# Opening of a two-block transformer kernel: two modulation chunks summed on TensorE, loads in a new order, bias products moved to two boundaries

## The chip, the cores and the metric

The kernel runs on one core of a Trainium2 chip, in one launch. The metric is device time in microseconds (us) of one execution. Three timed runs of the kernel before took 1763.45, 1764.44 and 1763.58 us; the median is 1763.58.

## The reference, cut to what matters

One sequence of 256 tokens with 1024 channels passes a first block of two layers and then a second block. Each layer of the first block has three sublayers, and each sublayer is modulated by a vector that depends on a conditioning vector `c` alone:

```python
c_act = jax.nn.silu(c)
for i in range(2):
    mod = c_act @ mod_w[i] + mod_b[i]                  # 1024 x 9216
    sh1, sc1, g1, sh2, sc2, g2, sh3, sc3, g3 = jnp.split(mod, 9, axis=-1)
    h = modulate(rmsnorm(x, norm_g[i, 0]), sh1, sc1)   # h * (1 + sc1) + sh1
    x = x + 0.5 * g1 * swiglu(h, ffn_w13[i, 0], ffn_w2[i, 0])
    h = modulate(rmsnorm(x, norm_g[i, 1]), sh2, sc2)
    x = x + g2 * (pool_ssd_mixer(h, ...) if i == 0 else mla_mixer(h, ...))
    h = modulate(rmsnorm(x, norm_g[i, 2]), sh3, sc3)
    x = x + 0.5 * g3 * swiglu(h, ffn_w13[i, 1], ffn_w2[i, 1])
```

The second block has an attention over compressed keys whose scores get a bias that depends on distance only: `rel_bias[t5_bucket(dist)]`, 32 buckets by 16 heads. All inputs and outputs are float32.

## The kernel before, in words

**Weights.** All matrices but `mod_w` come as a stream of 512 KB blocks through a ring of six places (`raw`). SyncE issues the loads, ScalarE rounds each block to a high part (`split_hi`, L189), VectorE subtracts to get the low part (`split_lo`, L195), and TensorE multiplies in three products per tile (`triple`, L829). SyncE refills a place when its low part is done.

**Modulation.** `mod_w` comes in 36 chunks of 512 columns, each as two halves of 1 MB on ScalarE's DMA queue (`mod_load`, L332). A half holds four tiles of 128 rows. VectorE multiplies the eight tiles of a chunk by `c_act`, one scalar per partition, and adds them up (`mod_products`, L355 for the first, L358 for seven more). That leaves a sum over eight tiles that still has to be summed over 128 partitions: TensorE does it with a product by ones (`mod_turn`, L368: four float32 products, each two weight loads in the trace). Chunks 0 to 3 hold the shift and scale of the first sublayer, so they stand ahead of everything; the other 32 are worked in during the feed-forward blocks.

**Opening.** ScalarE issues chunks 0 to 2, waits for the columns and constants on POOL's queue (`first_in`), and computes `cact` (L419). SyncE loads blocks 0 and 1 at once and the rest after chunk 3 has landed. POOL issues columns (with `c` in them), constants, one-hots, `x`, rows and positions, then sums lanes (L307, L310) and later loads `small`. VectorE goes through chunks 0 and 1, the low parts of blocks 0 and 1, the normalisation of `x` (L489, after ScalarE's squares, L465, and POOL's roots, L471, L474), then chunks 2 and 3. TensorE computes the bias products meanwhile: `bias_products` forms the one-hot product that gives the u rows (L434, two float32 passes over 512 columns) and 2 x 15 products of 32 rows and 16 columns (L438), then turns of the four chunks with wide products of the identity between them (`keep_busy`, L425), whose results are not used.

**First boundary.** `turn` transposes the normalised rows on TensorE (L700). VectorE and ScalarE empty each tile with scale and shift (L721, L735), and split it (L747, L758). The transposes of tile 3 and later wait for the modulation columns, since they use the same PSUM bank. `bias_keep` (L448, L450) then copies the u rows and two bias tiles on VectorE. `ffn(0, ...)` follows: the first large products are L829, ScalarE's silu of the gate L1148, VectorE's product L1196.

**Later boundaries.** Between two sublayers VectorE adds the residual (L1319, L1322), ScalarE squares (L556), and TensorE transposes by products with a diagonal (L697), after seven `keep_busy` products in most places (`busy=7`). `norm_x` is called with them after `ffn(1, ...)` and after `ffn(2, ...)`. The first of these two also turns a late modulation chunk on TensorE (L368).

**Order.** Each engine runs its own list in order. DMA queues are SyncE's (stream), ScalarE's (modulation) and POOL's (the rest); instructions wait on semaphores with constant counts.

Of the kernel before, what the change touches and what calls it, by code (L numbers as in the profile page):

```python
# [26 lines left out]
P = 128  # L27
D = 1024
# [50 lines left out]
def build(nc, a):  # L79
    n_stream = N_BLOCKS  # L80
    ctx = ExitStack()
    with ctx:
# [92 lines left out]
        small_in, x_in, onehot_in = Count("small_weights_landed"), Count("x_landed"), Count("onehots_landed")  # L175

# [114 lines left out]

        @block.gpsimd
        def _(pool):
            for dst, src in ((cols[:, :], a["cols"]), (cst[:, :], a["const"])):
                pool.dma_start(dst, src).then_inc(first_in.sem, first_in.up(16))
            for dst, src in ((oh, a["onehot"][:, 0:512]), (ohd, a["onehot"][0:32, 512:1024]),
                             (relx[0:32, :], a["small"][0:32, SML["relb"][0]:SML["relb"][1]])):
                pool.dma_start(dst, src).then_inc(onehot_in.sem, onehot_in.up(16))
            pool.dma_start(x[:, :, :], a["x"].rearrange("(q p) d -> p q d", p=P)).then_inc(x_in.sem, x_in.up(16))
            for dst, src in ((rowv[:, :], a["rows"][0:1, :].to_broadcast([P, 48])), (posi[:, :], a["positions"])):  # L300
                pool.dma_start(dst, src).then_inc(inputs.sem, inputs.up(16))
            GE.memset(relx[32:33, :], NEG).then_inc(G.sem, G.up())
            pool.wait_ge(G.sem, G.n)
            GE.memset(st[:, 60:62], -0.5).then_inc(G.sem, G.up())
            pool.wait_ge(first_in.sem, first_in.n)
            lanes = [cs("ident", 32 * g, 32 * g + 32).unsqueeze(1).to_broadcast([P, 4, 32]) for g in range(4)]
# [4 lines left out]
            pool.wait_ge(mod_landed[1][1], 16)  # L311
            pool.dma_start(small[:, :], a["small"]).then_inc(small_in.sem, small_in.up(16))
# [11 lines left out]
        def mod_load(act, half, c, extra=0):  # L324
            if isinstance(c, int) and c < 3:
                pass
            elif isinstance(c, int) and c <= PRE:
                act.wait_ge(mod_step, max((c - 3) * 8 + 4 * half + 4, extra))
            else:
                act.wait_ge(mod_step, c * 8 + 4 * (half - 1))  # L330
# [3464 lines left out]
```

## Time and profile before

| what | value |
|---|---|
| median of three timed runs | 1763.58 us |
| profiled execution, span from first to last instruction | 1764.7 us (no time outside the span is given) |
| TensorE, products (weight loads) | 1669.9 us, 95% (1500.6 us, 85%) |
| VectorE | 1290.2 us, 73% |
| ScalarE | 933.4 us, 53% |
| POOL | 86.6 us, 5% |
| mean granted TensorE clock | 0.993 |
| DMA | 352.76 MB, 200 GB/s |

The profile gives busy shares per engine over the whole span. PE is TensorE's products, PEld its weight loads, DVE VectorE, ACT ScalarE, SP SyncE; a q behind a name is that engine's issue of a DMA. L12 is a line of the kernel before. A busy TensorE is not one at its peak, since products are pipelined; the distance between two weight loads says more. An arrow in brackets gives idle time before an instruction and what ended it.

### The profile page before, as it was taken

The numbers are of one execution on the slowest core, as the hardware profiler recorded it, in microseconds if no ns is written. First come the engines' busy times: TensorE is split into PE (matmuls) and PEld (weight loads), VectorE is DVE, ScalarE is ACT, GpSimd is POOL, SyncE is SP. The second block draws the span as 40 slices with busy tenths as digits, with TensorE's granted clock in tenths as the row PEclk, the third lists the DMA queues.
The fourth block names the chain that finished last, engine by engine and source line by source line (L and its number), as shares of the span: only waits on it lengthen the run. The fifth ranks groups of instructions, "written<-read, shape, count | busy, mean of one in ns | idle before, by whom it ended". The sixth has DMA issues, their size and how long they took to land.

```text
span 1764.7 us, 31956 instructions
## 1 busy us (share of the span) xinstructions
PE 1669.9 (95%) x11230; PEld 1500.6 (85%) x11230; DVE 1290.2 (73%) x2161; ACT 933.4 (53%) x1664; POOL 86.6 (5%) x151
## 2 busy tenths in 40 slices
PE   6899999999999999999999999999988899999998
PEld 5899989888999889998777888898976789988886
DVE  6888888768888888876566666679888565456665
ACT  1544457644444544445575555555467845555553
POOL 2000010300000100000000000000000000000000
PEclk9999999999999999999999999999999999999999
DMA  8888866757888888865433766444633155446561
GB/s 348 311 295 297 306 173 204 156 203 249 300 292 307 236 293 302 294 184 175 131 108 70 240 191 185 148 148 151 186 97 91 49 191 168 143 136 198 191 184 65
DMA packets 123657, 352.76 MB, mean 200 GB/s; under 512 B 9851, under 2 KB 52875, under 8 KB 114225
## 3 DMA queue, kind: packets, MB, share of 16 engines
q1 hardware_dynamic: 108128, 262.18, 46.4%
q10 hardware_dynamic: 12432, 78.65, 13.8%
q0 software_dynamic: 3008, 10.74, 1.9%
q8 instruction: 58, 0.95, 0.2%
q14 instruction: 31, 0.25, 0.0%
HBM read 347.31 MB, written 4.22 MB: 199 GB/s over the span
## 4 chain that ended last, share of the span: by engine, by line
PE 55%; DVE 20%; issue 11%; ACT 8%; DMA 4%; ACTq 1%; POOL 1%; DVEq 0%; POOLq 0%; SPq 0%
PE ps L829 36%; PE ps L1062 8%; PE ps L1063 4%; DVE w_lo L195 4%; DVE arena L358 4%; DVE arena L2680 2%; ACT w_hi L1116 2%; ACT w_hi L189 2%; DVE w_lo L1127 1%; DMA gate_scratch<-gcol 1%; DMA resid<-in_x 1%; DVE resid L1322 1%; DVE act_s L1196 1%; DMA grow<-gate_scratch 1%; ACTq L332 1%
## 5 line engine op out<-in xcount | busy, mean ns | idle before, releaser
L829 PE MATMUL ps<-t_both,w_hi 128*128 128x256 f32 x3952 | 725.9, 285 | 10.1 <-DVE t_both L758 5.7
L829 PEld LDWEIGHTS ps<-t_both,w_hi 128*128 128x128 f32 x3952 | 615.0, 191 | 23.5 <-issue 10.6
L829 PE MATMUL ps<-t_both,w_lo 128*128 128x256 f32 x1976 | 558.5, 283 | 1.3 <-issue 1.3
L195 DVE TENSOR_TENSOR w_lo<-raw,w_hi 128x1024 fp32r<-128x1024 f32 x240 | 288.6, 1222 | 122.6 <-ACT w_hi L189 122.4
L829 PEld LDWEIGHTS ps<-t_both,w_lo 128*128 128x128 f32 x1976 | 376.6, 191 | 0.2
L1127 DVE TENSOR_TENSOR w_lo<-raw,w_hi 128x1024 fp32r<-128x1024 f32 x258 | 313.6, 1221 | 83.0 <-ACT w_hi L1116 82.9
L1116 ACT ACTIVATE w_hi<-raw 128x1024 fp32r<-128x1024 f32 x258 | 268.8, 1053 | 120.2 <-PE ps L829 79.2
L189 ACT ACTIVATE w_hi<-raw 128x1024 fp32r<-128x1024 f32 x240 | 248.2, 1053 | 143.1 <-PE ps L829 99.6
L1062 PE MATMUL ps<-t_both,w_hi 128*128 128x512 f32 x640 | 226.7, 398 | 0.0
L829 PE MATMUL ps<-w_hi,g_hi 128*128 128x512 f32 x440 | 176.8, 402 | 14.4 <-DVE g_lo L1199 11.9
L1063 PE MATMUL ps<-t_both,w_lo 128*128 128x256 f32 x640 | 179.7, 281 | 0.0
L358 DVE SCALAR_TENSOR_TENSOR arena<-arena,cact 128x512 f32<-128x512 f32 x231 | 173.2, 750 | 5.0
L829 PE MATMUL ps<-w_lo,g_hi 128*128 128x512 f32 x440 | 173.9, 395 | 0.0
L829 PE MATMUL ps<-w_hi,g_lo 128*128 128x512 f32 x440 | 173.9, 395 | 0.0
L829 PE MATMUL ps<-w_hi,t_both 128*128 128x512 f32 (+1 forms) x544 | 157.4, 374 | 6.6 <-ACT arena L2252 1.5
L1062 PEld LDWEIGHTS ps<-t_both,w_hi 128*128 128x128 f32 x640 | 120.2, 188 | 29.7
L1063 PEld LDWEIGHTS ps<-t_both,w_lo 128*128 128x128 f32 x640 | 120.8, 189 | 0.8
L829 PEld LDWEIGHTS ps<-w_hi,g_hi 128*128 128x128 f32 x440 | 83.6, 190 | 41.2 <-DVE g_lo L1199 13.5
L829 PEld LDWEIGHTS ps<-w_hi,t_both 128*128 128x128 f32 x544 | 95.9, 189 | 25.4 <-DVE w_lo L195 3.6
L829 PE MATMUL ps<-w_lo,t_both 128*128 128x512 f32 (+1 forms) x272 | 100.2, 368 | 0.0
L829 PEld LDWEIGHTS ps<-w_lo,g_hi 128*128 128x128 f32 x440 | 83.6, 190 | 18.9
L2680 DVE SCALAR_TENSOR_TENSOR arena<-arena,cols 128x256 f32<-128x256 f32 x240 | 98.8, 473 | 0.0
(378 smaller groups left out, 1662.4 us busy)
## 6 DMA issues: line engine op xcount, KB each, us to landing
raw<-in_stream SPq DMA_DIRECT2D x498, 512.0 KB, 4.5
arena<-in_mod_w ACTq DMA_DIRECT2D x72, 1024.0 KB, 7.2
grow<-gate_scratch POOLq DMA_DIRECT2D x6, 512.0 KB, 7.7
u_scratch<-u_keep ACTq DMA_DIRECT2D x1, 3072.0 KB, 36.8
arena<-u_scratch POOLq DMA_DIRECT2D x8, 256.0 KB, 3.3
small<-in_small POOLq DMA_DIRECT2D x1, 1368.0 KB, 11.2
resid<-in_x POOLq DMA_DIRECT2D x1, 1024.0 KB, 18.9
arena<-in_mem POOLq DMA_DIRECT2D x1, 1024.0 KB, 5.4
```

The source lines that it names most:

```text
L189: E.activation(w_hi[:, s, :], raw[:, s, :], ACT.Copy).then_inc(hi_done, 1)
L195: VE.tensor_tensor(w_lo[:, s, :], raw[:, s, :], w_hi[:, s, :].bitcast(F32), ALU.subtract).then_inc(lo_done, 1)
L332: act.dma_start(mraw[pair][half], (a["mod_w"][c, half, :, :] if isinstance(c, int) else a["mod_w"][bass.ds(c, 1), half, :, :].rearrange("a ...
L358: VE.scalar_tensor_tensor(out=total, in0=w, scalar=cact[:, k:k + 1], in1=total, op0=ALU.mult, op1=ALU.add).then_inc(mod_step, 1)
L829: last = TE.matmul(out, lhs, rhs, start=start and i == 0, stop=stop and i == 2)
L1062: TE.matmul(bank[:, :], wh[:, k, :], t_both[:, :, k, :], start=k == 0, stop=False)
L1063: last = TE.matmul(bank[:, 0:L], wl[:, k, :], t_hi[:, k, :], start=False, stop=k == KT - 1)
L1116: E.activation(w_hi[:, s, :], raw[:, s, :], ACT.Copy).then_inc(hi_done, 1)
L1127: VE.tensor_tensor(w_lo[:, s, :], raw[:, s, :], w_hi[:, s, :].bitcast(F32), ALU.subtract).then_inc(lo_done, 1)
L1196: VE.tensor_tensor(act_s[:, t, L:2 * L], ps[4 + t][:, L:2 * L], act_s[:, t, 0:L], ALU.mult).then_inc(gated, 1)
L1322: VE.tensor_tensor(x[:, q, fs], x[:, q, fs], product[:, f, :], ALU.add).then_inc(V.sem, V.up())
L2680: VE.scalar_tensor_tensor(out=cv[:, tile, :], in0=cin[:, tile, k:k + L], scalar=col("dw_w", 8 * k + tile), in1=cv[:, tile, :], op0=ALU.mul ...
```

## The change

`c` has a load of its own, first on SyncE's queue, and `cact` waits for that alone. Chunks 1 and 3 no longer go through VectorE: `mod_columns` multiplies each 128 x 128 tile of the chunk, as the stationary side, by one column of `cact`, eight products into each of four columns of PSUM. VectorE keeps chunks 0 and 2. POOL holds `x`, constants, the other columns and one-hots until the first half of chunk 1 has landed; SyncE holds the stream until chunk 2 has landed; chunk 3 is issued when VectorE has read each half of chunk 0; `small` is loaded after chunk 4. The low parts of blocks 0 to 2 follow the normalisation.

In the opening TensorE now does: chunk 1, turn of chunk 0, chunk 3, turn of chunk 2, u rows (384 columns). The 30 bias products and the 14 `keep_busy` products are gone from there. The distances and the bias table are loaded again when `ffn(1, ...)` begins, and 15 bias products take the place of the seven `keep_busy` products at each of two later boundaries; ScalarE copies each result after the boundary.

```diff
+            sp.dma_start(col("c", 0, 8), a["cols"][:, COL["c"][0]:COL["c"][1]]).then_inc(c_in.sem, c_in.up(16))
             for s in range(RING):
-                if s == 2:
-                    sp.wait_ge(mod_landed[0][1], 32)
+                if s == 0:
+                    sp.wait_ge(mod_landed[2][1], 16)
                 sp.dma_start(raw[:, s, :], a["stream"][s, :, :]).then_inc(landed[s], 16)
...
             GE.memset(st[:, 60:62], -0.5).then_inc(G.sem, G.up())
+            pool.wait_ge(mod_landed[1][0], 16)
+            pool.dma_start(x[:, :, :], a["x"].rearrange("(q p) d -> p q d", p=P)).then_inc(x_in.sem, x_in.up(16))
+            for dst, src in ((cst[:, :], a["const"]), (cols[:, rest], a["cols"][:, rest])):
+                pool.dma_start(dst, src).then_inc(first_in.sem, first_in.up(16))
...
+            elif isinstance(c, int) and c == 3:
+                act.wait_ge(mod_step, 4 * half + 4)
+            elif isinstance(c, int) and c == PRE:
+                act.wait_ge(mod_cols, PRE)
...
+        def mod_columns(pe, c):
+
+            for half in range(2):
+                pe.wait_ge(mod_landed[mod_pair(c)][half], mod_landings(c))
+            for j in range(4):
+                at = 32 * (4 * c + j)
+                for k in range(KT):
+                    last = TE.matmul(ps[7][:, at:at + 1], mraw[mod_pair(c)][k // 4][:, k % 4, j * P:(j + 1) * P],
+                                     cact[:, k:k + 1], start=k == 0, stop=k == KT - 1)
+            last.then_inc(mod_cols, 1)
...
-            act.wait_ge(first_in.sem, first_in.n)
+            act.wait_ge(c_in.sem, c_in.n)
             E.activation(cact[:, :], col("c", 0, 8), ACT.Silu).then_inc(A.sem, A.up())
+            for half in range(2):
+                mod_load(act, half, 3)
...
+        def distance_load():
+
+            @block.gpsimd
+            def _(pool):
+                pool.wait_ge(V.sem, V.n)
+                pool.wait_ge(A.sem, A.n)
+                pool.wait_ge(T.sem, T.n)
+                pool.wait_ge(used, blocks["pe"])
+                for dst, src in ((ohd, a["onehot"][0:32, 512:1024]),
+                                 (relx[0:32, :], a["small"][0:32, SML["relb"][0]:SML["relb"][1]])):
+                    pool.dma_start(dst, src).then_inc(distance_in.sem, distance_in.up(16))
+
+        def bias_products(pe, q):
+
+            pe.wait_ge(distance_in.sem, distance_in.n)
+            if q:
+                pe.wait_ge(A.sem, bias_kept[q - 1])
+            for n in range(N_CMP):
+                d0 = 256 + q * P - (16 * n + 31)
+                last = TE.matmul(ps[6][:, L + n * 16:L + (n + 1) * 16], ohd[:, d0:d0 + P], relx[0:32, :], start=True, stop=True)
...
+        normalize(lambda q: x[:, q, :], lambda q: ar(XN, QT, D)[:, q, :], first_norm, landed_first=x_in, scale_after=(0, 2))
...
         @block.tensor
         def _(pe):
+            pe.wait_ge(A.sem, silu_at)
+            mod_columns(pe, 1)
             pe.wait_ge(first_in.sem, first_in.n)
-            pe.wait_ge(inputs.sem, inputs.n)
             mod_turn(pe, 0, first=True)
-            mod_turn(pe, 1, first=True)
-            keep_busy(ps[4], 8)
+            mod_columns(pe, 3)
             mod_turn(pe, 2, first=True)
-            keep_busy(ps[4], 6)
-            mod_turn(pe, 3, first=True)
+            pe.wait_ge(G.sem, 1)
+            pe.wait_ge(onehot_in.sem, onehot_in.n)
+            TE.matmul(ps[0][0:16, 0:384], relx, oh[:, 0:384], start=True, stop=True).then_inc(T.sem, T.up())
...
+            pool.wait_ge(mod_landed[1][1], 32)
+            pool.dma_start(small[:, :], a["small"]).then_inc(small_in.sem, small_in.up(16))
...
+        distance_load()
         ffn(1, FG, PRE + FG + 1, (mod_at(0, 8), 0.5), next_mod=PRE + 2 * FG + 1)
 
-        norm_x(lambda k, n: col("norm_g", 24 + k, n), (mod_at(1, 0), mod_at(1, 1)), late_mod=PRE + 2 * FG, late_load=True, busy=7)
+        norm_x(lambda k, n: col("norm_g", 24 + k, n), (mod_at(1, 0), mod_at(1, 1)), late_mod=PRE + 2 * FG, late_load=True,
+               filler=lambda pe: bias_products(pe, 0))
+        bias_keep(0)
...
-        norm_x(lambda k, n: col("norm_g", 32 + k, n), (mod_at(1, 3), mod_at(1, 4)), early=2, busy=7)
+        norm_x(lambda k, n: col("norm_g", 32 + k, n), (mod_at(1, 3), mod_at(1, 4)), early=2, filler=lambda pe: bias_products(pe, 1))
+        bias_keep(1)
```

## Rows read from the trace of the kernel before

**Rows 1.** Chain of waits, 0 to 80 us: start, length (us), what.

```profile
36.02 0.76 DVE act_s L358
...
41.61 1.09 PE ps L368 x8
```

**Rows 2.** Timeline, all engines, 0 to 70 us: start, length, engine, line, instructions.

```profile
13.41 0.49 DVE L355 TENSOR_SCALAR arena<-arena,cact 128x512 f32<-128x512 f32 x1 [13.41 <-ACT cact L419]
...
13.93 5.69 DVE L358 SCALAR_TENSOR_TENSOR arena<-arena,cact 128x512 f32<-128x512 f32 x7
...
43.41 0.56 ACT L735 ACTIVATE tmp<-ps,modc,sg 128x256 f32<-128x256 f32 x1 [2.38 <-PE ps L700]
```

**Rows 3.** Timeline of TensorE's weight loads, 42 to 46.6 us.

```profile
42.42 0.94 PEld L700 LDWEIGHTS ps<-cst,arena 128*128 128x128 f32 x8
...
46.55 0.19 PEld L829 LDWEIGHTS ps<-t_both,w_hi 128*128 128x128 f32 x1
```

**Rows 4.** Timeline of TensorE's weight loads, 14 to 43 us.

```profile
17.73 12.87 PEld L438 LDWEIGHTS ps<-arena 32*128 32x128 f32 x60 [1.69 <-issue]
...
30.64 1.78 PEld L368 LDWEIGHTS ps<-cst,arena 128*128 128x128 f32 x8
...
34.01 3.53 PEld L425 LDWEIGHTS ps<-cst 128*128 128x128 f32 x16
...
38.87 1.42 PEld L425 LDWEIGHTS ps<-cst 128*128 128x128 f32 x12
```

**Rows 5.** Two lines' weight loads: duration in ns (least, median, most), starts, forms.

```profile
L438 PEld LDWEIGHTS ps<-arena x60: 284/328/333, 17.7 to 30.3; 32*128 32x128 f32 x60
...
L425 PEld LDWEIGHTS ps<-cst x182: 186/192/337, 34.0 to 1407.2; 128*128 128x128 f32 x182
```

**Rows 6.** Windows: busy time (count) by engine, granted clock, DMA share, GB/s.

```profile
4.00:32.00 28.00, 16.05 (x69) 14.36 (x69) 17.78 (x26) 6.06 (x12) 8.36 (x14) 1.00 1.02 407
...
64.00:68.00 4.00, 4.00 (x31) 3.81 (x30) 3.33 (x4) 0.94 (x1) 0.00 (x0) 1.00 0.85 235
```

**Rows 7.** DMA: first load's us to landing; queues from 14 to 20 us.

```profile
arena<-in_mod_w ACTq DMA_DIRECT2D x1, 1024.0 KB, 7.6
...
q10 hardware_dynamic: 226, 1.63, 66.1%
...
q0 software_dynamic: 231, 0.84, 35.2%
```

**Rows 8.** Timeline of TensorE's products, 14 to 46 us: the u product.

```profile
15.95 1.86 PE L434 MATMUL ps<-arena 33*16 33x512 f32 x2 [15.95 <-DMA arena<-in_small]
```

**Rows 9.** Windows of TensorE alone around idle stretches: busy (count), granted clock.

```profile
434.14:436.58 2.44, 0.00 (x0) 1.00 0.90 290
...
437.92:441.33 3.41, 3.41 (x11) 0.50 0.84 293
...
1286.62:1289.09 2.47, 0.01 (x2) 1.00 0.00 0
...
1356.10:1362.93 6.83, 5.48 (x13) 0.50 0.27 77
```

**Rows 10.** Timeline, all engines, 53 to 55 us: the first gate.

```profile
53.10 0.70 DVE L450 COPY biasc<-ps 128x240 f32<-128x240 f32 x2
...
54.05 0.38 ACT L1148 ACTIVATE act_s<-ps 128x256 f32<-128x256 f32 x1 [1.76 <-PE ps L829]
...
54.86 0.41 DVE L1196 TENSOR_TENSOR act_s<-ps,act_s 128x256 f32<-128x256 f32 x1
```

**Rows 11.** Timeline of TensorE's weight loads at the two boundaries.

```profile
597.63 1.75 PEld L425 LDWEIGHTS ps<-cst 128*128 128x128 f32 x14
...
600.87 0.19 PEld L697 LDWEIGHTS ps<-arena,resid 128*128 128x128 f32 x1 [1.48 <-ACT arena L578]
...
802.27 1.75 PEld L425 LDWEIGHTS ps<-cst 128*128 128x128 f32 x14
...
805.80 1.86 PEld L697 LDWEIGHTS ps<-arena,resid 128*128 128x128 f32 x16 [1.78 <-ACT arena L578]
```

More of the change, by code:

```diff
@@ L290, in build @@
         relx = ar(1024, 16, parts=slice(0, 33))
+        rest = slice(COL["c"][1], NCOL)
         @block.gpsimd
         def _(pool):
[L294 to L301, printed above, removed]
             GE.memset(relx[32:33, :], NEG).then_inc(G.sem, G.up())
@@ L425, in keep_busy @@
                 TE.matmul(bank[:, 0:P], ident, ident, start=True, stop=True)
-        def bias_products():
-            @block.tensor
-            def _(pe):
-                pe.wait_ge(G.sem, 2)
-                pe.wait_ge(onehot_in.sem, onehot_in.n)
-                TE.matmul(ps[0][0:16, :], relx, oh, start=True, stop=True).then_inc(T.sem, T.up())
-                for q in range(QT):
-                    for n in range(N_CMP):
-                        d0 = 256 + q * P - (16 * n + 31)
-                        last = TE.matmul(ps[1][:, (q * 16 + n) * 16:(q * 16 + n + 1) * 16], ohd[:, d0:d0 + P],
-                                         relx[0:32, :], start=True, stop=True)
-                last.then_inc(T.sem, T.up())
-            return T.n
@@ new lines, in bias_products, with bias_keep, _ @@
+        def bias_products(pe, q):
[5 more added lines that the diff above has]
+                last = TE.matmul(ps[6][:, L + n * 16:L + (n + 1) * 16], ohd[:, d0:d0 + P], relx[0:32, :], start=True, stop=True)
+            last.then_inc(T.sem, T.up())
+            bias_at[q] = T.n
+        def bias_keep(q):
+            @block.scalar
+            def _(act):
+                act.wait_ge(T.sem, bias_at[q])
+                E.activation(biasc[:, q, 0:N_CMP, :], ps[6][:, L:L + N_CMP * 16].rearrange("p (n h) -> p n h", h=16),
+                             ACT.Copy).then_inc(A.sem, A.up())
+            bias_kept[q] = A.n
@@ L493, in build @@
         first_norm = {(q, f): V.n for q in range(QT) for f in range(2)}
-        @block.scalar
-        def _(act):
-            for h in range(2):
-                split_hi(act, h)
-            for half in range(2):
-                mod_load(act, half, 3)
-        blocks["hi"] = 2
-        normalize(lambda q: x[:, q, :], lambda q: ar(XN, QT, D)[:, q, :], first_norm, landed_first=x_in, scale_after=2)
+        normalize(lambda q: x[:, q, :], lambda q: ar(XN, QT, D)[:, q, :], first_norm, landed_first=x_in, scale_after=(0, 2))
         blocks["hi"] = 3
@@ L534, in _ @@
             for half in range(2):
-                mod_load(act, half, PRE, extra=8 * PRE)
+                mod_load(act, half, PRE)
+        @block.gpsimd
+        def _(pool):
+            pool.wait_ge(mod_landed[1][1], 32)
+            pool.dma_start(small[:, :], a["small"]).then_inc(small_in.sem, small_in.up(16))
         rstd_diag = ar(XN - 256, QT, P)
@@ L674, in _ @@
                         keep_busy(ps[4], busy)
+                        if filler is not None:
+                            filler(pe)
                         pe.wait_ge(A.sem, entry[1])
@@ L1346, in norm_x @@
                      dst=lambda q: ar(XN, QT, D)[:, q, :], ready=ready or dict(x_ready), done=ready is not None,
[L1347 removed]
+                     mods_before=mods_before, early=early, columns=gain_and_scale, late_mod=late_mod, late_load=late_load, busy=busy,
+                     filler=filler)
             else:
```

63 lines of the change are left out of this document (34 added, 29 removed).

## The prediction, made before the changed kernel was run

> **What bounds the kernel now.** I read the chain of waits first, then the timeline of the opening, TensorE's weight loads, the loads' landings, the two boundaries that the change touches, and the stretches where the granted clock falls. The reader is to see the following.
>
> Until 42.7 us the chain runs along VectorE: it multiplies chunks 0 to 3 one after another, and the last step before the transposes is chunk 3's turn on TensorE [rows 1]. A chunk costs 0.49 + 5.69 = about 6.1 us [rows 2], so four cost 24.5 of VectorE's 28 us between 13.4 and 41.6. The first transpose weights load at 42.42, the first evacuation starts at 43.41 and the first large product at 46.55 [rows 2, 3].
>
> TensorE has time to spare there, but at the slow pace. 60 weight loads for the bias products take 17.73 to 30.64, 0.213 us each, the turns 1.71 per eight, and the 16 loads of the keep-busy products 3.41, again 0.213 each; after about 38.6 it is 0.111 [rows 4]. A load lasts 328 to 333 ns before that and 192 after [rows 5]. The column of the granted clock reads 1.00 all the while [rows 6], which these durations contradict: before 38.6 TensorE is at the lower level (1.2 GHz), after it at 2.4. What matters: 13 us of back-to-back narrow products, weight load against weight load, did not raise it; it rose some 4.5 us into 128-column work.
>
> DMA carries 407 GB/s from 4 to 32 us [rows 6]; the modulation queue takes 66% beside a POOL queue with 35% [rows 7].
>
> **The change part by part.**
>
> *c first.* A queue of its own carries 4 KB; cact can come by about 5.5 instead of 13.1 us (ScalarE's table load ends at 5.3). Nothing on the path wants it before 12 us: cost and gain nothing, at worst it lands like the old 288 KB at 9.5, still under cover of chunk 1's landing.
>
> *Loads.* The first load lands at 8.3 against competitors [rows 7]. With nothing else moving from about 2.2 us, four loads of 1.05 MB at 407 GB/s put chunk 1 in at 12.5; if x, let go at 9.9 by the first half of chunk 1, takes its share at once and leaves 65% to the last load, 13.9. I take 12.7. Chunk 3's end: six loads 6.3 MB, chunk 3 2.1, x, constants, columns and one-hots 1.9, and 0.5 to 1 MB of stream, which starts after chunk 2: 10.8 to 11.3 MB, so 28.7 to 30; I take 28.9. POOL's 1.9 MB with the constants are in by about 26. SyncE holds the whole stream until chunk 2 has landed (about 20); ScalarE's first split wants a block at about 24 and TensorE at 50. ScalarE's issue of chunk 4 now waits for the four turns instead of VectorE's step; behind it stand evacuations that need the same turns, and chunk 4 has till about 60, when VectorE multiplies it. On POOL the three lane sums and the two roots queue behind the constants, on VectorE the normalisation and three splits: done by about 34, needed at 45, so 10 us of cover.
>
> *Two chunks on TensorE.* A chunk is 4 x 8 products, each two weight loads of 128 columns: 64 loads. At 0.213 us that is 13.6 us, at 0.111 7.1. The nearest rows are the bias products and turns [rows 4]: slow level, I take 13.6. The order on TensorE is chunk 1, turn 0, chunk 3, turn 2, the u product:
> chunk 1 12.7 to 26.3; turn 0 to 28.0 (constants in at 26); chunk 3 from 28.9 to 42.5; turn 2 to 44.2. VectorE is done with chunk 2 by about 25: the 12 us taken off it buy nothing, since TensorE now ends last.
> The u product, formerly in VectorE's shadow, stands between turn 2 and the transposes: two passes of 512 columns took 1.86, about 0.85 apart [rows 8]; 384 columns make 2 x 0.64 = 1.3. The first transpose weights load at 45.5 instead of 42.42: +3.1. VectorE's addition of `mod_b` and the gain (from the turn's end at 42.7 to the evacuation at 43.41, 0.7 us) run beside the u product. Four slow transposes put the first evacuations at 46.6 against 43.41: +3.2.
>
> *A slow start of the first feed-forward block.* All 14 keep-busy products of the opening are gone, and nothing else there is wide, so the large products begin at the lower level. After the gap ending at 436.58 the clock was back at 441.33, 4.75 us later [rows 9]; the keep-busy run took about 4.5 [rows 4]. 4.4 us at half pace lose 2.2. Before, ScalarE was done with the gate's silu at 54.43 and VectorE took it at 54.86 [rows 10]: 0.4 of slack, net +1.8. The two bias copies that leave VectorE (0.70 us from 53.10 [rows 10]) then gain nothing, because it waits for TensorE; with a clock already up they would gain the 0.4.
> Opening: 3.2 + 1.8 = **+5.0**. Low end: clock up in time with the transposes, 3.2 - 0.4 - 0.3 for earlier landings = +2.5. High end: landings 1.2 later and 6.8 us slow, as from 1356.10 [rows 9], 3.2 + 1.2 + 3.0 = +7.4.
>
> *small later.* 1.4 MB move from 21.5 to after chunk 4's landing, near 57. That is 3.4 us of DMA at 407 GB/s, where it was 85% busy [rows 6]. ScalarE's splits there waited for VectorE and TensorE, not for a landing; I take 0, bound +2; no gain, because the bytes that are no longer moved at 21.5 to 32.7 stood in no wait of the new order beyond what the landings above already count.
>
> *Bias products at two boundaries.* Seven keep-busy products (14 loads) give way to 15 of the bias (30 loads). From 597.63 they last 3.3 us at 0.111 and end at 600.96, where the transposes came at 600.87; from 802.27 they end at 805.6, under 805.80 [rows 11]: +0.1 and 0. The price is the clock. Where TensorE sat idle 2.44 us it fell to 0.50 for 3.41 us [rows 9]; the same pattern follows three more gaps of 2.2 to 2.6 us (ending at 82.50, 641.62 and 1400), and it does not follow 2.47 us at 1286.62 [rows 9]. The narrow products did not raise it before; if they do not hold it either, each boundary now has 3.3 us of such work, where keep-busy left 1.3. One slow stretch loses half of 3.41 = 1.7 us, with the transposes of both boundaries on the chain. Bounds 0 and 3.4 (two stretches, the 6.83 us from 1356.10); I take four times in five of 1.7, 1.4 each, with the overshoot **+3.0** for both. ScalarE's two copies (about 0.4 each, as VectorE's) stand where it later waits for TensorE: 0, bound +0.8. The two reloads (66 KB) on POOL have the whole feed-forward block before they are wanted, and the gate row behind them comes at its end: 0.
>
> Sum: +5.0 + 3.0 = +8.0. The profiled execution's span is 1764.7, 1.1 above the median of the timed runs, 1763.58; durations differ by less than 0.1% for that, so I add to the median: **1771.6 us**.
>
> **Rivals.**
> *The one-column products run fast (faster).* If being busy back to back were enough for the clock, chunk 1 would end near 22, chunk 3 would wait for its landing at 28.9 and end at 36.0, turn 2 at 36.9, the u product at 37.5: the transposes come 4.9 earlier, the boundaries cost 0.1: about 1758.5. It decides at one point: whether the weight loads of chunk 3 come 0.11 or 0.21 apart. Against it stand the 13 us of [rows 4]. The Trainium skill, page "TensorE: Matmul & The Clock Gate", section "Why this matters for your kernels", would have one keep TensorE continuously busy for the fast clock; read so, this rival holds. The bias products were continuous and stayed at 0.213. Chance 0.06.
> *The clock is up by the first large product and holds at the boundaries.* The transposes are 128 columns wide and may raise it; the boundaries' narrow work may hold it, as the 1286.62 gap did. Then +2.5 to +3.3, about 1766.5, within what a measurement here tells from no change (0.2%, 3.5 us). Chance 0.15.
> *Two slow stretches at each boundary, and small delays the stream.* 5.0 + 6.8 + 2 = +13.8: 1777.4. For it: slow bias products last twice as long and so feed the next slow stretch. Against: wide transposes follow at once, and after 437.92 one stretch was enough. Chance 0.12.
>
> **How the numbers follow.** The forecast has 0.67; its own range is +2.7 to +10.5, 1766 to 1774. Taking in the unchanged case and most of the slow one, the range is 1764 to 1778; outside stay the fast rival and the far end of the slow one. Slower by over 0.2%: the forecast, the slow rival, less a little of the forecast's low end that falls within 3.5 us: 0.78. Faster by over 0.2%: 0.06 and a little for landings that I mis-sized: 0.07. Same: 0.15.
>
> **What would show it.** In the changed profile: weight loads of the one-column products 0.213 us apart and about 330 ns long; turn 2 ending near 44; VectorE idle from about 25; the first transpose near 45.5 and the first large product near 50, with half the usual count per us for some 4 us; granted clock 0.50 near 601 and 807. The forecast falls if those loads come 0.111 apart, if turn 2 ends before 42.4, or if the clock stays at 1.00 after both boundaries.

## The result and the profile after

The changed kernel took 1775.08 us (median of four executions, 1772.52 to 1777.47) beside 1763.86 for the kernel before on the same chip: a ratio of 1.0055, with a 95% interval of 1.0043 to 1.0067 (the quotient of the two medians, 1.0064, is another estimate of it). Run once more with a later group of kernels it took 1774.29 beside 1767.83, ratio 1.0037 (1.0024 to 1.0051). The kernel before had medians from 1763.9 to 1770.2 us in the five groups of runs, so kernels are compared by their ratio to the kernel before of their own group.

| what | after | before |
|---|---|---|
| profiled execution: its time, span | 1774.8 us, 1773.0 us | not given, 1764.7 us |
| TensorE, products (weight loads) | 1686.1 us, 95% (1515.2 us, 85%) | 1669.9 us, 95% (1500.6 us, 85%) |
| VectorE | 1278.8 us, 72% | 1290.2 us, 73% |
| ScalarE | 935.6 us, 53% | 933.4 us, 53% |
| mean granted TensorE clock | 0.992 | 0.993 |
| first large product's weights load | 52.35 us | 46.55 us |
| VectorE's first gate product | 60.86 us | 54.86 us |

VectorE lost 11.4 us of busy time and TensorE gained 16.2. The timeline of TensorE's products in after, 12 to 54 us (start, length, line, what; in brackets idle time and what ended it), answers [rows 2, 4 and 8]:

```profile
13.31 13.79 PE L391 MATMUL ps<-cact,arena 128*128 128x1 f32 x64 [13.31 <-DMA arena<-in_mod_w]
29.19 1.92 PE L381 MATMUL ps<-cst,arena 128*128 128x32 f32 x8 [2.08 <-DMA cols<-in_cols]
30.91 13.79 PE L391 MATMUL ps<-cact,arena 128*128 128x1 f32 x64
44.57 1.89 PE L381 MATMUL ps<-cst,tmp 128*128 128x32 f32 x8
46.39 1.46 PE L557 MATMUL ps<-arena 33*16 33x384 f32 x2
47.78 1.97 PE L741 MATMUL ps<-cst,arena 128*128 128x128 f32 x8
```

L391 are the one-column products, L381 the turns, L557 the u product, L741 the first transposes. Two chunks of 64 products take 13.79 us each. The second lies on the path as a whole. The first ends at 27.10, and what the path runs through there is `cols`, for which turn 0 waits another 2.08 us. VectorE, which used to set the end, waits in the same stretch (its timeline in after, 12 to 62 us):

```profile
31.83 0.89 DVE L528 TENSOR_SCALAR arena<-resid,st 128x512 f32<-128x512 f32 x2 [8.99 <-POOL st L516]
...
46.60 0.17 DVE L564 TENSOR_TENSOR modc<-ps,cols 128x16 f32<-128x16 f32 x1 [8.88 <-PE ps L381]
```

Two idle stretches of 8.99 and 8.88 us stand where chunks 1 and 3 used to be worked. The chain of waits of after from 0 to 60 us names the load behind the turn:

```profile
12.47 16.68 DMA cols<-in_cols
...
29.19 1.92 PE ps L381 x8
```

At the two boundaries, TensorE's weight loads in after (L474 are the bias products, L738 the transposes; compare [rows 11]), 601 to 615 us and 800 to 816:

```profile
601.75 3.42 PEld L474 LDWEIGHTS ps<-arena 32*128 32x128 f32 x30 [0.35 <-issue]
605.20 2.22 PEld L738 LDWEIGHTS ps<-arena,resid 128*128 128x128 f32 x16
...
808.61 3.93 PEld L474 LDWEIGHTS ps<-arena 32*128 32x128 f32 x30 [0.35 <-issue]
812.57 3.70 PEld L738 LDWEIGHTS ps<-arena,resid 128*128 128x128 f32 x17
```

And the windows of TensorE over what follows (window, length, busy (count), granted clock, DMA share, GB/s):

```profile
606.62:610.03 3.41, 3.41 (x18) 0.50 0.83 296
811.42:818.25 6.83, 6.83 (x33) 0.50 0.00 0
```

The clock fell to its lower level (1.2 GHz) 1.4 us behind the first set of bias products and 2.8 us into the second. The shift of after against before, read at the same instructions of both traces: first gate +6.0; at 88 us +5.4 (before has a stretch at 0.50 from 82.93, after has none there); at 390 us +4.7; at 409 +4.4 and at 447 +3.7 (before's stretch at 437.92 [rows 9] is absent); first gate of `ffn(2)` +6.0; behind the second boundary +8.8; end +8.3. So: opening 6.0, two stretches spared -1.3, about -1 between 88 and 409 us, first boundary 2.2, second 2.8, rest -0.5. Most of that -1 is one pause of TensorE in before, marked issue (it waited for nothing that the profile shows); after pauses 0.39 us near the same place. The line is from the timeline of before's products, 325 to 346 us:

```profile
333.57 0.28 PE L829 MATMUL ps<-t_both,w_lo 128*128 128x256 f32 x1 [1.26 <-issue]
```

### The profile page after: what moved, and what is told of

Same layout as the page of the kernel before. It is cut to its first block, busy times and chain, and to the rows that moved or that the text cites. A ratio compares the mean times of both kernels' runs of the same rounds, so it can differ in the third digit from the quotient of the medians.

```text
span 1773.0 us, 32083 instructions
## 1 busy us (share of the span) xinstructions
PE 1686.1 (95%) x11286; PEld 1515.2 (85%) x11286; DVE 1278.8 (72%) x2143; ACT 935.6 (53%) x1666; POOL 83.9 (5%) x152
## 3 DMA queue, kind: packets, MB, share of 16 engines
q10 hardware_dynamic: 12432, 78.65, 13.6%
## 4 chain that ended last, share of the span: by engine, by line
PE 76%; DVE 12%; ACT 5%; issue 4%; DMA 1%; POOL 0%; ACTq 0%; DVEq 0%; POOLq 0%
PE ps L870 54%; PE ps L1103 8%; PE ps L1104 4%; DVE w_lo L196 3%; DVE arena L2728 2%; ACT w_hi L190 2%; DVE arena L371 1%; PE ps L738 1%; DMA cols<-in_cols 1%; PE ps L391 1%; DVE resid L1363 1%; DMA arena<-in_mod_w 1%; PE ps L474 0%; PE ps L381 0%; PE ps L3536 0%
## 5 line engine op out<-in xcount | busy, mean ns | idle before, releaser
L870 PE MATMUL ps<-w_hi,g_hi 128*128 128x512 f32 x440 | 176.5, 401 | 13.8 <-DVE g_lo L1240 11.6
```

The lines of the kernel that those rows point to most:

```text
L870: last = TE.matmul(out, lhs, rhs, start=start and i == 0, stop=stop and i == 2)
```

## The experiments

**One chunk back on VectorE.** After, with chunk 3 on VectorE again and its turn behind the u product.

```diff
-                return 4 * c
-            return c * 8 - 16
+                return {0: 0, 2: 8, 3: 16}[c]
+            return c * 8 - 8
...
-        normalize(..., landed_first=x_in, scale_after=(0, 2))
+        normalize(..., landed_first=x_in, scale_after=(0, 2, 3))
...
-            mod_columns(pe, 3)
```

> The changed kernel with chunk 3 back on VectorE (chunk 1 stays on TensorE, u product ahead of turn 3). Theory (one-column products at the slow pace end last): VectorE multiplies chunk 3 from about 23.7 to 32.1, turn 3 ends by about 35.7, VectorE then normalises and splits till 38, and the first large product starts near 41 instead of 52.4: some 10 us off the changed kernel, about 1765. Rival (the loads end last, the landings of chunk 3 and of the constants at 29): the first large product moves by no more than 2 us, about 1773.

Measured: 1768.42 us, ratio 1.0005 (0.9994 to 1.0016). The first large product came at 43.62, 8.8 us ahead of after and 3.0 ahead of before. VectorE's timeline in that run, 20 to 46 us:

```profile
24.24 0.48 DVE L368 TENSOR_SCALAR act_s<-arena,cact 128x512 f32<-128x512 f32 x1 [0.90 <-DMA arena<-in_mod_w]
24.76 2.32 DVE L371 SCALAR_TENSOR_TENSOR act_s<-arena,cact,act_s 128x512 f32<-128x512 f32 x3
29.73 3.54 DVE L371 SCALAR_TENSOR_TENSOR act_s<-arena,cact,act_s 128x512 f32<-128x512 f32 x4 [2.64 <-DMA arena<-in_mod_w]
```

Chunk 3 costs VectorE 6.3 us of work there, begins half loaded and ends at 33.3, where TensorE's 13.79 us ended at 44.7. The 8.8 us are what the path got back with the second one-column chunk. They are less than the 11 expected, because the path of this run ends elsewhere: turn 3 was done at 36.60, but the addition of `mod_b` started at 39.54, behind VectorE's low parts. What the opening gained over before was given back: the boundaries had a stretch of 6.83 us at 0.50 each, at 596.04 and 804.26. Of the ten executions, the two with the highest mean clock (0.993) took 1763.23 us.

**The boundary part alone.** Before, with the bias products moved to the two boundaries, nothing else.

```diff
+        distance_load()
         ffn(1, FG, PRE + FG + 1, (mod_at(0, 8), 0.5), next_mod=PRE + 2 * FG + 1)
...
-        norm_x(..., late_mod=PRE + 2 * FG, late_load=True, busy=7)
+        norm_x(..., late_mod=PRE + 2 * FG, late_load=True, filler=lambda pe: bias_products(pe, 0))
+        bias_keep(0)
```

> The kernel before, with the bias products in the two later boundaries alone (opening, loads and keep-busy products as before, u product of 384 columns in its old place). Theory (each boundary pays for a slow clock and for its length): +2.2 and +2.8 us as between the two traces, -0.4 for the copies that leave VectorE: about 1768.5, granted clock 0.50 behind at least one of the boundaries. Rival (the whole loss is in the opening): 1763 to 1765.

Measured: 1772.18 us, ratio 1.0032 (1.0021 to 1.0044). The profiled execution was its fastest, 1766.99, and had no fall at either boundary, against the expectation: they cost 0.5 and 0.3 us there. The 5 us that the median has beyond stand in executions of which no trace is kept. The mean granted clock was 0.993 in the profiled one and 0.985 to 0.989 in the six others, which took 1771.18 to 1773.49 us: they ran longer at the lower level, and where they did is not known. The trace shows something else, in TensorE's weight loads from 14 to 50 us:

```profile
24.38 1.78 PEld L369 LDWEIGHTS ps<-cst,arena 128*128 128x128 f32 x8 [9.77 <-issue]
...
27.75 3.53 PEld L426 LDWEIGHTS ps<-cst 128*128 128x128 f32 x16
35.19 1.78 PEld L369 LDWEIGHTS ps<-cst,tmp 128*128 128x128 f32 x8 [3.90 <-DVE tmp L359]
36.84 2.68 PEld L426 LDWEIGHTS ps<-cst 128*128 128x128 f32 x12
41.17 1.78 PEld L369 LDWEIGHTS ps<-cst,act_s 128*128 128x128 f32 x8 [1.65 <-DVE act_s L359]
```

Without the 12.87 us of bias products the turns and keep-busy products (L426) run early, at 27.75 instead of 34.01 [rows 4], TensorE then waits 3.90 and 1.65 us, and the loads of the last turn are again 0.21 apart: the opening lost 1.4 us. The bias products had been what placed the keep-busy products.

**The opening alone.** After, with seven keep-busy products back at both boundaries; the bias stays zero, its products and reloads are left out.

```diff
-               filler=lambda pe: bias_products(pe, 0))
-        bias_keep(0)
+               busy=7)
```

> The changed kernel with seven keep-busy products at the two boundaries as before; the bias products are left out and the bias is set to zero. Theory: the opening alone costs +6.0 at the first gate, little is given back: about 1769.5, first large product at 52.4, granted clock 1.00 at both boundaries. Rival (the boundaries carry the loss): 1764 to 1766.

Measured: 1769.87 us, ratio 1.0018 (1.0009 to 1.0028). No stretch at 0.50 stood at the boundaries, and they came out 0.5 and 1.0 us shorter than in before. The opening cost more than in after, 8.3 us at the first gate: 1.1 of the difference because chunk 1's weights landed later (it began at 14.23, and the first large product stood at 53.54), 1.2 because the clock came up at 57.43, 3.9 us behind that product instead of 1.2. TensorE's windows on both sides of that point, in that run:

```profile
53.54:57.43 3.89, 3.89 (x20) 1.00 0.43 119
57.43:61.00 3.57, 3.57 (x32) 1.00 0.90 366
```

The column reads 1.00 in both, as in [rows 6]; the counts, 20 products in 3.89 us and 32 in 3.57, tell the level. Its span ends only 5.2 us behind before's: before's pause at 333 us, its stretch at 437.92 and the two shorter boundaries give the rest back. By the ratios the opening alone costs 3.2 us and the boundaries alone 5.7 (1.4 of them in their opening, by the trace), beside 9.7 and 6.5 for the whole change, so neither half carries the loss by itself.

**The clock raised ahead of the one-column products.** After, with 44 wide products ahead of chunk 1 and 15 behind it.

```diff
+            wide_products(44)
             pe.wait_ge(A.sem, silu_at)
             mod_columns(pe, 1)
+            wide_products(15)
```

> The changed kernel with 44 wide products (128 columns, of a constant tile) ahead of chunk 1 and 15 more between chunk 1 and turn 0, so that TensorE is at the fast level when the one-column products begin. Theory (they don't hold the clock): loads 0.111 us apart for the first 2 to 7 us, then 0.213; chunk 3 ends about 3 us earlier, total 3 us under the changed kernel. Rival (they don't raise the clock, but hold it): 0.111 throughout, chunk 3 takes 7.1 us, first large product 6 to 8 us earlier, total 1767.

Measured: 1775.87 us, ratio 1.0047 (1.003 to 1.0064). TensorE's windows and, behind them, its weight loads in that run:

```profile
4.50:14.74 10.24, 9.18 (x83) 1.00 1.01 426
14.74:31.81 17.07, 17.07 (x81) 0.50 1.02 381
31.81:35.22 3.41, 3.41 (x34) 1.00 1.00 411
35.22:55.70 20.48, 20.14 (x87) 0.50 0.56 200
```

```profile
13.77 12.87 PEld L401 LDWEIGHTS ps<-cact,arena 128*128 128x128 f32 x64 [1.22 <-issue]
...
32.40 0.97 PEld L391 LDWEIGHTS ps<-cst,arena 128*128 128x128 f32 x8
33.29 2.83 PEld L401 LDWEIGHTS ps<-cact,arena 128*128 128x128 f32 x21
```

The clock was up from 4.50. It fell 0.97 us into chunk 1, wide products raised it again at 31.81, and it fell once more 1.93 us into chunk 3. The first fall follows a gap of 1.22 us; ahead of the second TensorE had no gap at all. TensorE shows busy without a break through the first of these stretches (17.07 of 17.07) and nearly so through the second (20.14 of 20.48). So these products neither raised the clock nor held it, and the rival of the fast one-column products is out: not even a clock at 1.00 at their start gives them the 0.111 us pace beyond the first microsecond or two. The chunks took 12.93 and 12.07 us instead of 13.79, but the 3 us that were expected did not come: the 15 wide products stood ahead of turn 0, chunk 3 ended at 45.39 instead of 44.70, and the first large product stood 0.7 us behind after's.

**A wide filler of the same length.** After, with 15 keep-busy products at each boundary in place of the 30 bias products (the bias is left out). It was run in two groups, the second time beside after itself.

```diff
-               filler=lambda pe: bias_products(pe, 0))
-        bias_keep(0)
+               busy=15)
```

> The kernel after, with the 30 bias products of each of the two boundaries replaced by 15 wide keep-busy products of 512 columns (the bias then stays zero: it is left out). The two fillers take about the same time: the 30 weight loads took 3.42 us from 601.75 and 3.93 us from 808.61 in the trace of after, and 15 products of 512 columns at 0.21 us each are about 3.2 us. My theory (the bias products are a filler that the clock does not hold on, and they also run over the residual adds by about 1 and 1.8 us): the stretches at 0.50 at the two boundaries (3.4 us from 606.62, 6.8 us from 811.42) are gone, which gives back half their length, 1.7 and 3.4 us, and only the overrun of some 1 us each stays: about 4 us under after, near 1771. Rival (what costs is the length of the filler alone): the time stays that of after within 1 us, and the first gate of ffn(2) stands as far behind the end of ffn(1) as in after.

Measured: 1772.66 us, ratio 1.0012 (1.0003 to 1.0022), and beside after:

> The changed kernel with 15 wide keep-busy products instead of the 30 bias products at each boundary, on the same chip as the changed kernel itself. My theory (the bias products let the clock fall at the boundaries): 3 to 4 us under the changed kernel in the medians, by the two stretches at the low clock that it had there. Rival (the filler's length is what costs): within 1 us of it.

> The changed kernel once more, on the same chip as the two others of this call, since the median of the kernel before lay between 1763.9 and 1770.2 us in the calls so far. If the change's cost is in the order of the work, the first large product again stands 5 to 6.5 us behind before and the profiled execution is 6 to 10 us longer than 1764.7; if it was the luck of where the stretches at the low clock fell, the ratio to before comes down to 1.002 or less.

1769.95 us, ratio 1.0010 (1.0001 to 1.0019), against 1774.29 of after: 4.3 us less, where 3 to 4 were expected. TensorE's weight loads at the boundaries in the first of these runs:

```profile
601.34 3.54 PEld L451 LDWEIGHTS ps<-cst 128*128 128x128 f32 x30
605.39 1.86 PEld L739 LDWEIGHTS ps<-arena,resid 128*128 128x128 f32 x16 [0.51 <-ACT arena L618]
...
806.10 3.54 PEld L451 LDWEIGHTS ps<-cst 128*128 128x128 f32 x30
809.88 1.86 PEld L739 LDWEIGHTS ps<-arena,resid 128*128 128x128 f32 x16 [0.23 <-ACT arena L618]
```

The products are 128 columns wide (not 512, as the first expectation has it): 30 loads of 3.54 us, as long as the bias products' 3.42, and the transposes still wait for ScalarE behind them; the clock stayed at 1.00 at both boundaries in both profiles. The profile of after in the second group, however, had no fall at the boundaries either (span 1771.0, execution 1772.77, near the fast end of its 1771.2 to 1777.64), so the two traces don't show the 4.3 us. The mean granted clocks of the single executions do: 0.990 to 0.994 for after (0.9917 on average) and 0.992 to 0.995 with the wide filler (0.9941). An estimate from these: a mean lower by 0.0024 over 1770 us is 8.5 us more at half pace, or 4.2 us of delay where TensorE holds the kernel up. The two profiled executions had the same mean clock, 0.992, and took 1772.77 and 1772.23 us: at equal clock little is left for the filler's kind or for the reloads and ScalarE's copies, which are left out with the bias. So the length of the filler is not what costs. Over all profiled executions: with bias products at the boundaries the clock fell at both in four of six (after, the two experiments above with the opening's clock or chunk changed, and the next one), for 3.41 or 6.83 us; with wide products it fell at neither in seven of eight, and at the second alone in one. Read at the same instructions on both sides, a boundary with bias products cost 2.2 to 3.8 us over before's where the clock fell, and 0.5 or less where it didn't. The opening of after was +6.9 us at the first gate this time, its first large product 6.2 us behind before's and its span 6.3 us longer, as the expectation has it for a cost in the order of the work.

**Constants ahead of x.** After, with POOL's queue in another order and the u product behind chunk 1.

```diff
-            pool.dma_start(x[:, :, :], ...)      # moved behind the one-hots
...
             mod_columns(pe, 1)
+            TE.matmul(ps[0][0:16, 0:384], relx, oh[:, 0:384], start=True, stop=True).then_inc(T.sem, T.up())
```

> The kernel after, with const, the rest of cols and the one-hots issued ahead of x on POOL's queue, and the u product moved from behind turn 2 to right behind chunk 1. My theory (turn 0 waited 2.08 us on cols, which landed at 29.1 where I had put it at 26, and that wait is the larger part of the opening's miss): turn 0 follows chunk 1 at about 27.1 without a wait on cols, chunk 3 begins near 30.2 because its weights land at about 29, and the first transpose weight load stands near 45.6 where after had 47.78: about 2 us under after at the first large product, and about as much at the end. Rival (the landing of chunk 3's weights sets the sequence, and the earlier constants push it back): chunk 3 starts at 31 or later, and the first transpose stays within 0.7 us of after.

Measured: `cols` landed at 20.72 instead of 29.14. TensorE's products, 0 to 60 us:

```profile
27.10 1.46 PE L553 MATMUL ps<-arena 33*16 33x384 f32 x2
28.49 1.91 PE L381 MATMUL ps<-cst,arena 128*128 128x32 f32 x8
30.21 13.79 PE L391 MATMUL ps<-cact,arena 128*128 128x1 f32 x64
...
45.57 1.95 PE L741 MATMUL ps<-cst,arena 128*128 128x128 f32 x8
50.22 0.78 PE L870 MATMUL ps<-t_both,w_hi 128*128 128x256 f32 x2
```

The transposes start where they were expected, 2.2 us ahead of after, and so does the first large product. Chunk 3 does too, but by another wait: its weights had landed at 28.64, and it stands behind the u product and turn 0. At the first gate only 0.8 of it is left: the clock came up at 54.55, later than after's 53.66, so 4.3 us of large products ran at the lower level instead of 1.2. The time, 1774.84 with a ratio of 1.0016 (1.0005 to 1.0027) in its group, is under after's ratios, but not measured beside it; the end-to-end part of the expectation stays open.

**c first alone.** Before, with nothing but the load of `c`.

```diff
+            sp.dma_start(col("c", 0, 8), ...).then_inc(c_in.sem, c_in.up(16))
...
-            act.wait_ge(first_in.sem, first_in.n)
+            act.wait_ge(c_in.sem, c_in.n)
```

> The kernel before, with c loaded ahead of everything else and SiLU waiting for it alone; nothing else of the change. My theory (c first helps VectorE's first two chunks, and then the weights' landings bind again): chunk 0 begins near 6 instead of 9.5, but the last of the four chunks ends only about 1.4 us earlier (near 40.1 instead of 41.55), so the first large product comes some 1 to 2 us earlier than 46.55, and the time is 1 to 2 us under before, unless the keep-busy products, which stand at fixed places between the turns, leave the clock low at the first large product. Rival (c was the gate of the whole opening): everything moves by the full 3.5 us, and the first large product is near 43.

Measured: 1769.7 us, ratio 0.9995 (0.9983 to 1.0008). Chunk 0 began at 5.88, but the weights' landings bound again (2.61, 1.82 and 0.85 us of VectorE's waits), the last chunk ended at 40.82, and the first large product came 0.7 us earlier: under the 1 to 2 expected, and nothing that the time can tell.

**All four chunks on VectorE.** The boundaries of before; `c` first, a load order like that of the change, ScalarE scaling the normalised rows.

```diff
-        normalize(..., landed_first=x_in, scale_after=2)
+        normalize(..., landed_first=x_in, scale_after=3)
...
+            split_lo(dve, 0)
+            split_lo(dve, 1)
+            mod_products(dve, 3, range(KT), first=True)
...
-            keep_busy(ps[4], 8)
             mod_turn(pe, 2, first=True)
-            keep_busy(ps[4], 6)
+            keep_busy(ps[4], 18)
             mod_turn(pe, 3, first=True)
```

> The opening with all four chunks on VectorE and c first: the loads in the order of the changed kernel, the weights of chunk 3 also on ScalarE's queue, ScalarE instead of VectorE scaling blocks of the norm, the low parts of the split after chunk 2, bias products and 18 wide keep-busy products ahead of turn 3; the boundaries are those of the kernel before. My theory (four chunks cost VectorE some 6 us each at most, and one after the other without waits they are done near 33 to 36, where TensorE's one-column products need 13.8 us each and end at 44.6): the first transposes come at 35 to 37, the first large product at 38.5 to 41 against 46.55 before and 52.42 after; the time is 5 to 8 us under before, 1756 to 1759. Rival (the landing of the weights or ScalarE's scaling is late next): the first large product is not before 44, and the time is within 2 us of before.

Measured: 1765.78 us, ratio 0.9977 (0.9968 to 0.9987), yet the first large product stood at 46.90. The theory missed the opening; the profile's gain came later: 1.0 us by 88 us and 0.7 at 438, where before has its stretches at 0.50 and this execution has none, and 1.7 in between, of which 1.4 are before's pause at 333 us, which this execution doesn't have. So what made it shorter is not its opening. VectorE's timeline in it, 0 to 60 us:

```profile
31.96 2.62 DVE L196 TENSOR_TENSOR w_lo<-raw,w_hi 128x1024 fp32r<-128x1024 f32 x2 [4.81 <-ACT w_hi L190]
34.51 0.67 DVE L354 TENSOR_SCALAR act_s<-arena,cact 128x512 f32<-128x512 f32 x1
```

Chunk 3 stood behind low parts whose high parts ScalarE made only after the norm's squares.

**Chunk 3 ahead of the low parts.** The run before with two orders changed, and a third that is not printed here: ScalarE splits block 0 ahead of the norm's squares.

```diff
             split_lo(dve, 0)
-            split_lo(dve, 1)
             mod_products(dve, 3, range(KT), first=True)
+            split_lo(dve, 1)
...
-            keep_busy(ps[4], 18)
+            keep_busy(ps[4], 14)
```

> The kernel with all four chunks on VectorE, with three orders changed: ScalarE splits block 0 of the stream ahead of the norm's squares, VectorE does chunk 3 ahead of the low parts of blocks 1 and 2, and 14 keep-busy products instead of 18 stand ahead of turn 3. In the version it comes from VectorE was idle 4.81 us before 31.96 for the high parts, which ScalarE did only after the squares of x at 28.29, and chunk 3, whose weights lie ready from about 28 to 31, began at 34.51. My theory (the order on VectorE and ScalarE held the opening, not the loads): chunk 3 begins near 28.7 and ends near 35, turn 3 near 36, and the first large product stands at 41 to 42 against 46.90 in that version and 46.58 before; from there to the end the gain stays unless a stretch at the low clock takes it: 4 to 6 us under before. Rival (x, which lands at 27.75, and ScalarE's scaling behind it are late next): the first large product is not before 44.

Measured: 1765.34 us, ratio 0.9989 (0.9979 to 0.9998). Chunk 3 ended at 35.24 as expected, and the first large product still stood at 46.29. The number is the rival's, its reason isn't: ScalarE's scaling was done at 34.95. TensorE was late, by a wait that stands ahead of turn 0 (for the position row, which landed at 30.38), and the turns and slow keep-busy products ran behind it. Its products from 8 to 48 us:

```profile
30.47 1.89 PE L367 MATMUL ps<-cst,arena 128*128 128x32 f32 x8 [6.12 <-issue]
...
35.58 5.98 PE L426 MATMUL ps<-cst 128*128 128x128 f32 x28
41.41 0.98 PE L367 MATMUL ps<-cst,act_s 128*128 128x32 f32 x8
```

**The wait moved.** The same with one wait of TensorE behind turn 3.

```diff
             pe.wait_ge(first_in.sem, first_in.n)
-            pe.wait_ge(inputs.sem, inputs.n)
             mod_turn(pe, 0, first=True)
...
             mod_turn(pe, 3, first=True)
+            pe.wait_ge(inputs.sem, inputs.n)
```

> The last version with all four chunks on VectorE, with one wait moved: TensorE waits for the position row and its companion (which lie behind x in POOL's queue) behind turn 3 instead of ahead of turn 0. In the version it comes from turn 0 began at 30.47 after 6.12 us without work, though VectorE was done with chunk 0 before 12 and TensorE with the other early products at 24.3, so turns 0 to 2 and the 28 slow keep-busy passes (35.58 to 41.41) ran one behind the other up to turn 3 at 41.41, while VectorE had ended chunk 3 at 35.24. My theory (that wait is what set the end of the opening there): turn 0 follows at about 24.5, the keep-busy products run from about 29.5 to 35.5, turn 3 starts near 35.6, the first large product stands at 41 to 42, and the time is 4 to 6 us under before (ratio 0.9965 to 0.9978). Rival (x and the norm, done at 34.95 on ScalarE, or the loads bind): the first large product stays at 44 or later, and the ratio stays above 0.998.

Measured: 1761.14 us beside 1765.17, ratio 0.9977 (0.9968 to 0.9987), 4.0 us faster. TensorE's products, 8 to 48 us:

```profile
24.25 1.92 PE L367 MATMUL ps<-cst,arena 128*128 128x32 f32 x8
...
29.39 5.56 PE L426 MATMUL ps<-cst 128*128 128x128 f32 x28
35.86 1.08 PE L367 MATMUL ps<-cst,act_s 128*128 128x32 f32 x8 [0.91 <-DVE act_s L357]
...
42.23 0.78 PE L844 MATMUL ps<-t_both,w_hi 128*128 128x256 f32 x2
```

The last turn now starts on VectorE's last product, and the first large product stands 4.3 us ahead of before and 10.2 ahead of after. The first gate is 3.9 ahead of before, the end 4.1: the theory held. This kernel has the changed kernel's early `c` and nearly its load order, with no chunk on TensorE, and is faster than before, where the changed kernel is slower; which of its parts earn how much was not separated.

## Why the prediction was right, and where its steps were off

*Sign and size.* Forecast +8.0 us; the medians make it +11.2 and +6.5, the ratios +9.7 and +6.5, the profiled spans +8.3 and +6.3. The time, 1771.6 against 1775.08 and 1774.29, was 3.5 and 2.7 us short: both lie a little above the forecast's own range (1766 to 1774), on the way to the slow rival's 1777.4, and inside the wide one. Part of that is the base: every execution profiled after the prediction took 1.8 us more than its span, so the execution that the sum was made against took about 1766.5, which is 2.9 above the median where the prediction put 1.1.

*One-column products at the lower level.* Right: 13.79 us each against 13.6, loads 333 ns long, and with the clock raised beforehand they kept the fast pace for no more than two microseconds. This sets the sign of the opening: taking one of the two away made it 8.8 us shorter. It is not the whole sign of the result, since the boundaries alone made the kernel slower too (1.0032). VectorE's idle time came as forecast, from 22.8 instead of 25.

*Landings.* Chunk 1 was put in at 12.7 and started at 13.31; chunk 3's weights were put at 28.9 and came at 29.07. The constants were not: "POOL's 1.9 MB with the constants are in by about 26", and `cols` landed at 29.14. The share had been read from a stretch with two queues [rows 7]. The DMA queues in after from 12 to 29 us (packets, MB, share of the engines' time) show three:

```profile
q10 hardware_dynamic: 607, 4.32, 61.1%
q0 software_dynamic: 502, 1.88, 27.9%
q1 hardware_dynamic: 204, 0.77, 12.1%
```

q0 is POOL's: 27.9% instead of 35, beside a stream that came in at 19.7. Turn 0 waited 2.08 us, chunk 3 began at 30.91, and the first transpose weights loaded at 47.78 where 45.5 was forecast. This landing is the largest miss of the opening: chunk 3's weights were there 1.84 us before it began. With the constants first they loaded at 45.36; 1.4 of those 2.4 us are the u product, moved in the same experiment.

*Slow start of the feed-forward block.* Mis-sized, too large: +1.8 was forecast from the first large product to the first gate; it was +0.2 in after and +0.7 in its second profile, +1.3 and +1.5 with the opening alone and with the constants first. The mechanism is there, but the clock rose 1.2, 2.4, 3.9 and 4.3 us into the large products in these four, not 4.4; that the transposes ahead of them count for this is likely, but no run varies them. The opening's +5.0 came out as +6.0 and +6.9: the term up to the first large product, +3.2, was 2.6 and 3.0 us too small (+5.8 and +6.2), this one 1.6 and 1.1 too large. That the sum came near is in part the luck of two misses of opposite sign.

*Boundaries.* The overshoot of +0.1 and 0 was +0.56 and +0.3: from the end of the products ahead to the transposes it is 0.35 (a gap that the filler's waits open) + 3.42 + 0.03 = 3.80 us, against 3.24 and 3.53 in [rows 11]. The second figure is from the profile without falls; with the clock falling under the bias products they took 3.93. The clock's term, 1.4 us a boundary, has the right cause and is too small: half the length of the stretches, over the six profiles with bias products there, is 1.7 and 2.3 us on average. Where +3.0 was forecast for both boundaries, the first profile of after has +5.0, with one boundary as in the forecast and the other as in the slow rival, and the second profile well under +1. The forecast of one stretch in four of five is too sure on when (four of six) and too small on length (6.83 us in six of the eight falls, counted by boundary). With wide products the price is gone, 4.3 us in the medians with a higher mean clock, so the term is shown to be the clock's and not the filler's length. One of the prediction's own signs of being wrong, a clock at 1.00 after both boundaries, did come in the second profile of after: that execution was longer than before's by its opening alone.

*What the sum didn't hold.* The stretches at the lower clock that before has at 82.93 and 437.92 came or stayed away from one execution to the next, in kernels whose code there is the same, and moved the rest by 0.6 to 0.7 us each; the second profile of after has the first of them.

## What to carry to other kernels

Work moved to an idle engine must be priced at the pace that the engine has in that stretch, read from the spacing of its instructions, not from the clock column or its busy share: here a chunk took TensorE 13.8 us and VectorE about 6. Filler and keep-busy work has two effects, how long it lasts and what it leaves the clock at; replacing wide filler by useful narrow products kept the first here and lost the second in four profiles of six. When a stage of early work is moved or taken out of an engine's list, look at what it was doing besides: here the bias products once placed the keep-busy products, and once covered a wait of 6 us on small loads. And when one execution is compared with another, look for steps that have nothing to do with the change: the pause of 1.26 us in before's profile looked like a gain of after and of the kernel with four chunks on VectorE.

## What the runs showed of the hardware

TensorE was busy, weight load behind weight load, and still had its clock taken down: it read 0.50 for 17.07 and 20.48 us from within runs of one-column products, in the second case from 1.93 us after they had followed other work without a gap. The Trainium skill, "TensorE: Matmul & The Clock Gate", section "Why this matters for your kernels", asks for a TensorE that is kept continuously busy; these two stretches show that busy in the profile's sense was not enough here. The same code also did not meet the same clock each time: bias products at a boundary cost 0.5 us or less in two profiled executions of six and brought a stretch of 3.41 or 6.83 us at 0.50 in the other four. The spread of the times goes with the clock: the changed kernel's second group runs from 1771.20 us at a mean clock of 0.994 to 1777.64 at 0.990. Where in the kernel the longer executions lost it is not known, as only one execution of each kernel and group has a trace.
